# Reordering the opening of the mix stage: which tile's work comes first

## The edit

TensorE runs `inter` of the first sample tile ahead of the rest of the prompt's projection. ScalarE squares the first sample tile before it copies the rows for the gates, and the second gate row goes to banks 2 and 5. VectorE norms the first sample tile before it forms the prompt's sum. TensorE transposes that tile before `inter` of the second, and `inter` of the third comes after the first half of the projection. The preparation of the router's weights is split and moved.

```diff
--- before.py
+++ after.py
@@ -938,7 +938,6 @@
                 if j == 2:
                     pe.wait_ge(sem["r_gy"], by("r_gy", l * NT + 1))
                     pe.wait_ge(sem["a_rowcp"], by("a_rowcp", l + 1, 3))
-                    pe.wait_ge(sem["r_o"], by("r_o", n - 1, 2))
                 if t + 1 < NT:
                     pe.wait_ge(sem["s_b"], by("s_b", l + 1, 2 * (NT - 1 - t)))
                 if j > 2:
@@ -981,11 +980,11 @@
                 if c1 == DC:
                     mm.then_inc(sem["r_out"], 1)
 
-            def gate_blocks(i, lo):
+            def gate_blocks(i, lo, apart=1):
 
                 for b in range(DC):
                     k = 2 * ((16 if i < 2 else 40) + b) + i % 2
-                    mm = pe.matmul(bank[:, lo + b // 4, (b % 4) * P:(b % 4 + 1) * P], cst[0:96, C_ID + k:C_ID + k + 1].broadcast_to([96, P]), mod_rows,
+                    mm = pe.matmul(bank[:, lo + b // 4 * apart, (b % 4) * P:(b % 4 + 1) * P], cst[0:96, C_ID + k:C_ID + k + 1].broadcast_to([96, P]), mod_rows,
                                    start=True, stop=True)
                 mm.then_inc(sem["a_rowmm"], 1)
 
@@ -1295,34 +1294,42 @@
                             mm = pe.matmul(bank[rows(g), 6 + d, 0:256], l_tm[:, 4, g * HD:(g + 1) * HD], l_v2[:, d, g * 256:(g + 1) * 256], start=True, stop=True)
                         mm.then_inc(sem["l_dS"], 1)
                 arrive(pe)
-                project_first(l, 1, 0, 2)
                 inter(l, 1)
-                project_first(l, 1, 2, 8)
+                project_first(l, 1, 0, 4)
                 meet(pe, l, 3)
                 pe.wait_ge(sem["l_incD"], by("l_incD", l * NT + NT))
                 turn(bank[0:96, 6, 0:P], mod[:, :, :].rearrange("p k c -> p (k c)")).then_inc(sem["a_rowmm"], 1)
+                project_first(l, 1, 4, 8)
                 pe.wait_ge(sem["a_rowcp"], by("a_rowcp", nl, 1))
                 gate_blocks(0, 6)
-                pe.wait_ge(sem["a_rowcp"], by("a_rowcp", nl, 2))
-                gate_blocks(1, 6)
+                pe.wait_ge(sem["r_o"], by("r_o", l * NT + 2, 2))
+                gate_blocks(1, 2, 3)
+                n = l * NT + 2
+                turn_y(n)
                 inter(l, 2)
-                for j in range(1, NT):
+                project(n, 0)
+                inter(l, 3)
+                project(n, 1, 0, 4)
+                pe.wait_ge(sem["r_fold"], by("r_fold", nl, 4))
+                pe.matmul(bank[:, 4, 0:2 * NE], ones, r_bt, start=True, stop=True).then_inc(sem["a_rowmm"], 1)
+                pe.wait_ge(sem["r_o"], by("r_o", n + 2, 2))
+                turn_sum(n - 1)
+                project(n, 1, 4)
+                router(n - 1, 0)
+                pe.wait_ge(sem["r_fold"], by("r_fold", nl))
+                pick(n - 1)
+                for j in range(2, NT):
                     n = l * NT + j + 1
                     turn_y(n)
                     if j + 2 < NT:
-                        inter(l, j + 2, n - 2 if j >= 2 else None)
+                        inter(l, j + 2, n - 2)
                     project(n, 0)
-                    if j == 1:
-                        pe.wait_ge(sem["r_fold"], by("r_fold", nl, 4))
-                        pe.matmul(bank[:, 4, 0:2 * NE], ones, r_bt, start=True, stop=True).then_inc(sem["a_rowmm"], 1)
                     if j + 2 < NT:
                         pe.wait_ge(sem["r_o"], by("r_o", n + 2, 2))
                     turn_sum(n - 1)
                     project(n, 1, 0, 4)
-                    router(n - 1, int(j > 1))
+                    router(n - 1, 1)
                     project(n, 1, 4)
-                    if j == 1:
-                        pe.wait_ge(sem["r_fold"], by("r_fold", nl))
                     pick(n - 1)
                 turn_sum(l * NT + NT)
                 router(l * NT + NT, 1)
@@ -1607,6 +1614,12 @@
                 act.wait_ge(sem["a_rowmm"], by("a_rowmm", nl, i + 2 + i // 2))
                 ev(gate_row[:, i // 2, i % 2, :], bank[:, lo:lo + 2, :].rearrange("p a b -> p (a b)")).then_inc(sem["a_rowcp"], 1)
 
+            def take_split_gate_row(nl, i, banks):
+                act.wait_ge(sem["a_rowmm"], by("a_rowmm", nl, i + 2 + i // 2))
+                for half, bk in enumerate(banks):
+                    last = ev(gate_row[:, i // 2, i % 2, half * 512:(half + 1) * 512], bank[:, bk, :])
+                last.then_inc(sem["a_rowcp"], 1)
+
             def squares_x(n):
                 act.wait_ge(sem["r_x1"], by("r_x1", n))
                 act.wait_ge(sem["r_rv2"], before("r_rv2", n))
@@ -1660,12 +1673,12 @@
 
                 act.wait_ge(sem["l_st"], by("l_st", l * NT + NT))
                 act.wait_ge(sem["z_st"], by("z_st", l * NT + NT))
+                squares_o(l, 1)
                 act.wait_ge(sem["a_rowmm"], by("a_rowmm", nl, 1))
                 ev(mod_rows, bank[0:96, 6, 0:P]).then_inc(sem["a_rowcp"], 1)
+                roots(l * NT + 2)
                 take_gate_row(nl, 0, 6)
-                squares_o(l, 1)
-                roots(l * NT + 2)
-                take_gate_row(nl, 1, 6)
+                take_split_gate_row(nl, 1, (2, 5))
                 for j in range(1, NT):
                     n = l * NT + j + 1
                     take_yT(n)
@@ -2070,13 +2083,22 @@
                 dve.scalar_tensor_tensor(out=lg_all[:, t, :], in0=bank[:, 1, 0:NE], scalar=small[:, 2:3], in1=r_bias[:, int(t > 0), :],
                                          op0=ALU.mult, op1=ALU.add).then_inc(sem["r_lgc"], 1)
 
+            def second_scales(nl):
+                ln = Link(dve, "r_fold", nl)
+                dve.memset(r_wr, 0.0)
+                ln(spread(24, 8, scale2, shift2))
+
             def router_weights(nl):
                 ln = Link(dve, "r_fold", nl)
-                ln(dve.memset(r_wr, 0.0))
+                ln.i = 1
                 for cd in range(2):
                     tt(r_wb[:, cd], w_r[:, :, :], bc(shift2[:, cd, :], NE))
                     last = tt(r_wr[:, cd, :, 0:NE], w_r[:, :, :], bc(scale2[:, cd, :], NE))
                 ln(last)
+
+            def router_biases(nl):
+                ln = Link(dve, "r_fold", nl)
+                ln.i = 2
                 for cd in range(2):
                     ln(dve.tensor_reduce(r_bt[:, cd, :], r_wb[:, cd].rearrange("p c e -> p e c"), AX, ALU.add))
 
@@ -2135,33 +2157,39 @@
                 for t in range(NT):
                     tile_l(l, t, l * NT + t + 1)
                 arrive(dve)
+                second_scales(nl)
                 mix_states(l, 1)
                 mix_gate(l, 1)
                 meet(dve, l, 3)
+                router_weights(nl)
                 sums(l * NT + 2)
                 means(l * NT + 2)
+                normed(l, 1)
+                router_biases(nl)
                 dve.wait_ge(sem["a_rowcp"], by("a_rowcp", nl, 2))
                 gated(0, l * NT + 1)
-                normed(l, 1)
-                spread(24, 8, scale2, shift2)
                 mix_states(l, 2)
                 mix_gate(l, 2)
                 sums(l * NT + 3)
                 means(l * NT + 3)
-                router_weights(nl)
+                normed(l, 2)
+                mix_states(l, 3)
+                dve.wait_ge(sem["a_rowmm"], by("a_rowmm", nl, 4))
+                dve.tensor_copy(r_bias, bank[:, 4, 0:2 * NE].rearrange("p (a b) -> p a b", a=2)).then_inc(sem["r_fold"], 1)
+                take_sum(l * NT + 1)
+                second_norm(l * NT + 1)
+                mix_gate(l, 3)
+                sums(l * NT + 4)
+                means(l * NT + 4)
                 dve.wait_ge(sem["a_rowcp"], by("a_rowcp", nl, 3))
-                for j in range(1, NT):
+                for j in range(2, NT):
                     n = l * NT + j + 1
-                    if j >= 2:
-                        logits(MIX[j - 2], n - 2)
-                        gated(1, n - 1)
+                    logits(MIX[j - 2], n - 2)
+                    gated(1, n - 1)
                     if j + 1 < NT:
                         normed(l, j + 1)
                     if j + 2 < NT:
                         mix_states(l, j + 2)
-                    if j == 1:
-                        dve.wait_ge(sem["a_rowmm"], by("a_rowmm", nl, 4))
-                        dve.tensor_copy(r_bias, bank[:, 4, 0:2 * NE].rearrange("p (a b) -> p a b", a=2)).then_inc(sem["r_fold"], 1)
                     second_norm(n - 1)
                     if j + 2 < NT:
                         mix_gate(l, j + 2)
```

## The computation

```python
o, s = bidirectional_recurrence(...)          # per group; sample scans start from cached states
o = head_norm(o, ...) * silu(g)               # three groups, joined to 1024 columns
y = jnp.concatenate([y_hg, y_ssd, y_ret], axis=-1) @ p["w_out"][l]
x = x + g1 * y                                # gated residual
h = rms_norm(x, p["norm2_g"][l]) * (1 + sc2) + sh2
aff = jax.nn.softmax((h @ w_router).astype(jnp.float32), axis=-1)
gate, idx = lax.top_k(jnp.swapaxes(aff, 1, 2), cap)
```

## The kernel as it stood

| what | value |
|---|---|
| time, median of 3 | 2702.46 us (2702.3 to 2703.09) |
| span of the profiled execution | 2702.8 us |
| PE busy | 2498.5 us (92%) |
| DVE busy | 1208.3 us (45%) |
| ACT busy | 634.6 us (23%) |
| POOL busy | 729.1 us (27%) |
| PE's share of the chain that ended last | 89% |

### Its profile

The page is one execution under the profiler, slowest core; times in us unless marked ns, Lnnn a source line. Parts: engine busy times, 40 slices in busy tenths (PEclk is TensorE's granted clock), DMA queues, the critical chain, the costliest instruction groups (busy, mean ns, idle before and its releaser), DMA issues.

```text
span 2702.8 us, 44185 instructions
## 1 busy us (share of the span) xinstructions
PE 2498.5 (92%) x16914; PEld 1836.5 (68%) x16914; DVE 1208.3 (45%) x2626; ACT 634.6 (23%) x1403; POOL 729.1 (27%) x780
## 2 busy tenths in 40 slices
PE   6999999999898799999879999999989948999994
PEld 4888866665554487878668886666555526878773
DVE  1555445547774412122135554554677661122122
ACT  2444321122222111111034542212222211111111
POOL 0000044446230043333300002444542102333332
PEclk8999999999898799999989999999999968999997
DMA  8533321215343888787653333122244365887874
GB/s 301 185 134 131 110 91 63 74 68 181 120 159 115 323 295 281 273 303 266 190 180 127 127 105 124 69 83 76 87 165 145 127 225 182 287 288 268 306 244 158
DMA packets 224965, 475.31 MB, mean 176 GB/s; under 512 B 27726, under 2 KB 82094, under 8 KB 222382
## 3 DMA queue, kind: packets, MB, share of 16 engines
q1 hardware_dynamic: 204206, 416.63, 43.3%
q0 software_dynamic: 14336, 37.76, 5.6%
q10 hardware_dynamic: 6272, 18.87, 1.9%
HBM read 392.07 MB, written 81.15 MB: 175 GB/s over the span
## 4 chain that ended last, share of the span: by engine, by line
PE 89%; DVE 4%; DMA 3%; issue 2%; ACT 1%; POOL 0%; SPq 0%; POOLq 0%; DVEq 0%; ACTq 0%
PE bank L903 18%; PE bank L872 16%; PE bank L913 9%; PE bank L996 8%; PE bank L879 7%; PE bank L865 5%; PE bank L824 5%; PE bank L1095 3%; PE bank L853 3%; PE bank L858 2%; PE bank L919 2%; ACT work L1367 1%; PE bank L832 1%; PE bank L1286 1%; PE bank L950 1%
## 5 line engine op out<-in xcount | busy, mean ns | idle before, releaser
L903 PEld LDWEIGHTS bank<-work 128*128 128x128 f32 x4096 | 510.9, 192 | 16.6 <-issue 16.6
L903 PE MATMUL bank<-work 128*128 128x144 f32 x4096 | 512.1, 288 | 2.0 <-DVE work L1717 2.0
L1367 ACT ACTIVATE work<-bank 128x256 f32<-128x256 f32 (+6 forms) x604 | 230.2, 408 | 1140.5 <-PE bank L903 331.7
L872 PE MATMUL bank<-work 128*128 128x512 f32 (+1 forms) x1152 | 465.1, 555 | 13.5 <-ACT work L1367 6.5
L872 PEld LDWEIGHTS bank<-work 128*128 128x128 f32 x1152 | 214.2, 192 | 219.9 <-issue 204.2
L1717 DVE TENSOR_TENSOR work<-work 128x256 f32<-128x256 f32 (+10 forms) x588 | 323.5, 593 | 65.4 <-ACT work L1367 46.9
L1367 ACT ACTIVATE work<-work 128x256 f32<-128x256 f32 (+5 forms) x390 | 216.9, 590 | 431.2 <-DVE work L1872 188.6
L1717 DVE TENSOR_TENSOR work<-bank,work 128x144 f32<-128x144 f32 (+2 forms) x200 | 82.3, 419 | 520.7 <-ACT work L1367 513.9
L2476 POOL DMA_INDIRECT x_d<-work x128 | 168.0, 1312 | 435.5 <-DVE work L1965 406.2
L824 PE MATMUL bank<-cst,work 128*128 128x128 f32 (+2 forms) x1196 | 156.8, 271 | 91.1 <-DVE work L2222 30.0
L913 PE MATMUL bank<-work 128*128 128x512 f32 x512 | 236.6, 605 | 0.0
(11 more groups left out here) (186 smaller groups left out, 2604.4 us busy)
## 6 DMA issues: line engine op xcount, KB each, us to landing
work<-in_w_gate_dram SPq DMA_DIRECT2D x32, 2048.0 KB
work<-in_w_up_dram SPq DMA_DIRECT2D x32, 2048.0 KB
work<-in_w_down_dram SPq DMA_DIRECT2D x32, 2048.0 KB, 11.7
work<-in_w_ada_dram SPq DMA_DIRECT2D x32, 1024.0 KB, 5.5
work<-sum_d SPq DMA_DIRECT2D x18, 1024.0 KB, 5.5
work<-in_w_ada_dram SPq DMA_DIRECT2D x8, 2048.0 KB, 10.9
work<-in_w_in_dram SPq DMA_DIRECT2D x8, 2048.0 KB, 15.4
hT_d<-work SPq DMA_DIRECT2D x18, 512.0 KB, 4.0
```

The costliest lines, as they stand in the source:

```text
L872: mm = pe.matmul(bank[:, bk, 0:w.shape[-1]], h[:, ch, :], w[:, ch, :], start=(ch == 0), stop=(ch == DC - 1))
L903: mm = pe.matmul(bank[:, 4 + f, o:o + CAP_S + CAP_P], w[:, ch, f * P:(f + 1) * P], e_xt[:, ch, :], start=(ch == 0), stop=(ch == DC - 1))
L1367: return act.activation(out, in_, func, **kw)
```

## Expected

TensorE bounds the kernel, but each layer's opening waits on a serial chain; 14 to 15 us gained per layer, some 28 us for both, gives 2674.5 us, range 2669 to 2690.

## On the chip

Run time went down by 0.92%.

The kernel after takes 2678.03 us (median of 4 runs, 2675.81 to 2678.27) against 2702.52 us before: 24.5 us less, a ratio of 0.9908 with a 95% interval of 0.9894 to 0.9922. The profiled execution's span is 2676.0 us against 2702.8.

What follows compares the result with a forecast made beforehand.

Steps and rivals of the forecast that it cites:

- That 16 us a layer were lost and 14 would come back: Each layer's opening: 26.6 us of TensorE work in 42.9 us, about 16 us lost; 14 to 15 us gained per layer.
- the term for what idle time would be left: Opening after the change: under 1 us of TensorE idle left, before the second tile's states, which await the prompt's gating.
- That the norm would end 8 us earlier and the load land before it is asked for: First layer's opening: norm ends near 683.5 us, 8 us earlier; load lands near 692, third tile's states asked for near 695.
- That the order of norm and prompt's sum lies on the path: Opening's serial chain: gate rows, squares, sums, prompt's sum, then first tile's norm, ending at 691.33 us; change norms the tile first.
- That the clock would stay up: Opening: with under 1 us of idle left, TensorE's clock should stay up, where 0.60 was granted from 687.8 to 706.0 us.
- The prediction's way to a slower kernel: Opening: short waits still drop the clock, costing some 16 us more per layer, about 2704 to 2709 us; slower given 0.05.
- That later stages only shift: Stages after the opening: they only move in time; no size of their own was given.

## Afterwards

### Why the prediction was right

The main cause of the measured outcome: in each layer's opening TensorE waited for a chain through the other engines, from the first sample tile's squares over its norm to the load into the buffer that the norm frees, and for the prompt's sum on the way, and its clock fell for the work behind these waits (0.60 granted over 18.2 us in the first layer). The change starts that chain earlier and gives TensorE work in the meantime. From the end of the tile stage, which comes ahead of the mix stage, to the second sample tile's transposes it takes 39.9 and 39.6 us in the two layers instead of 53.2 and 52.3, 26.1 us less, which is the whole of the measured 24.5 us within its interval (21 to 29 us).

- **That 16 us a layer were lost and 14 would come back.** The prediction counted 26.6 us of TensorE work at full clock in a stretch of 42.9, and forecast 28 us for both layers, 2674.5 us. The traces show 13.3 and 12.8 us, and the time is 2678.03 us. The mechanism held; the term for what idle time would be left, under 1 us, was too small: 3.1 us are left in the first layer and 2.9 in the second. Besides the wait of 1.0 us before the second tile's states, which had been foreseen, there is one of 1.6 us (0.9 in the second layer) before the router's last step, and 0.5 us at the opening's start. ScalarE copies the router's columns only behind the squares of the third tile, and these wait 3.6 us for VectorE, as its timeline in the kernel after shows:

```profile
710.66 1.06 ACT L1374 ACTIVATE work<-work 128x1024 f32<-128x1024 f32 x1 [3.61 <-DVE work L1730]
711.62 0.26 ACT L1374 ACTIVATE work<-bank 128x128 f32<-128x128 f32 x1
```

- **That the norm would end 8 us earlier and the load land before it is asked for.** The norm ends 14.3 us into the opening instead of 21.8, 7.6 us sooner (8 were forecast), and the load lands 4.6 us before the third tile's states begin. When those states were put back behind the second tile's, TensorE waited 2.4 us for the load, the openings grew by 4.4 and 5.1 us, and the kernel took 2686.16 us.
- **That the order of norm and prompt's sum lies on the path.** With the sum put ahead of the norm again the kernel took 2690.62 us, and with the squares put behind the first gate row 2692.67 us; each alone loses about half of the gain or more, through a wait of 4.3 or 5.2 us before the transposes. The parts do not add up: these two and the third tile's states, undone one by one, cost 19 us in the first layer's opening, where all that was gained is 13.3. And the norm's place alone, in the kernel before, gave 2700.38 us, no measurable difference, because TensorE then waited 5.0 us for the prompt's sum. Each part removes one of several waits that stand behind one another.
- **That the clock would stay up.** It did: 1.00 over the whole opening, where 0.60 had been granted from 687.8 to 706.0 us. The prediction's way to a slower kernel was that short waits would lower it, and the experiments show that this danger was real. With the sum ahead of the norm, the wait of 4.3 us left a clock of 0.68 behind it; with four extra products in that wait, the transposes started just as late, but the opening was 3.7 us shorter in the first layer and 4.2 in the second, and the kernel took 2679.64 us instead of 2690.62. The kernel before with extra products in its waits had a clock of 1.00 and took 2694.17 us: that recovered 4.1 and 3.3 us a layer, about 3 tenths of what the change gained, and the other 7 tenths came only with the shorter chain. A count of TensorE's idle time alone would say otherwise. In the first layer's opening the kernel before waits 8.6 us and the kernel after 3.1, so 5.5 of the 13.3 us are less idle time and 7.8 are products that run faster; but part of the slow products lay ahead of the wait for the load, where they lengthened nothing. TensorE's waits there in the kernel before (in all, times, longest), and the third tile's states behind the load in its chain:

```profile
PE bank L950 <- DMA work<-qe_d: 4.7, 1, 4.7
PE bank L950 <- DVE work L1717: 2.3, 1, 2.3
PE bank L988 <- ACT work L1367: 1.6, 2, 1.1
```

```profile
699.80 3.73 PE bank L950 x32
```

  The Trainium skill, in "TensorE: Matmul & The Clock Gate", section "HAM oscillation — how this bites in real kernels", says that a wait for a transfer can put the array back to half its clock. The traces agree: the same 32 small products take 3.73 us behind the wait for the load and 1.98 us elsewhere.
- **That later stages only shift.** The stretches behind the two openings are 1.6 and 2.0 us shorter in the profile, so nothing was given back there; why they are shorter is not shown. What the prediction could not know is the start of the program, which put the first layer's opening 3.0 us later in this profile; of the 3.5 us between forecast and median, 1.9 are the openings (26.1 instead of 28), and how much of the rest the start explains stays open.

### What to carry to other kernels

Where the busiest engine waits at a stage's opening, follow the chain to the buffer release that lets the transfer start, and move ahead of that release only what it needs; then move independent work of the busy engine into the time that the transfer takes. Count such reorderings as a whole, since one of them alone can yield nothing, while each of the three undone here gave back between a third and six tenths. A wait of TensorE has a second price in the clock of the work behind it; products that keep it busy tell the two apart.

### What was not expected of the hardware

How sharply a wait of a few us is paid twice. With the third tile's states put back behind the second's, TensorE waited 2.4 us for the load, and the states and projection behind it took 16.8 us instead of 13.6; behind the waits of 4.3 and 5.2 us, with the sum or the squares put back, the transposes took 1.97 us instead of 1.09; behind the kernel after's waits of 1.0 and 1.6 us the clock stayed at 1.00. Products whose results nobody uses paid here where they only fill such a wait: the kernel before became 9 us faster with 11 of them in each layer, and the load that it waits for landed 30.3 us into the opening with and without them.

The start of the program varies: over all profiles the first tile's input projection began between 41.4 and 45.3 us and the first opening between 668.0 and 672.5 us, with the same code up to there.
